# Three of five streamed query-weight blocks made resident, and the opening of the expert phase reordered, in a two-block transformer kernel

## The chip, the cores and the metric

The kernel is one program on one core of a Trainium2 chip. The metric is the device time of one execution in microseconds (us). A profile's clock starts at 0 with its span; all places below are on that clock.

## The reference

A first block (gated mixing, feed-forward, gated embedding) runs ahead of two layers. Layer 0 mixes by retention, layer 1 by latent attention. Each layer ends in a product-key expert step. For 256 tokens, 8 heads and 16 chosen experts per head, it fetches a row of `u` and a row of `v`:

```python
q = (xb @ w_q).reshape(PEER_TOKEN_BLOCK, PEER_HEADS, 2, PEER_HALF)
s = jnp.einsum('thcd,hckd->thck', q, sub_keys).astype(jnp.float32)
s1, i1 = lax.top_k(s[:, :, 0], PEER_TOPK)
s2, i2 = lax.top_k(s[:, :, 1], PEER_TOPK)
...
top_s, pos = lax.top_k(cand_s, PEER_TOPK)
eidx = jnp.take_along_axis(cand_i, pos, axis=-1)
gate = jax.nn.softmax(top_s, axis=-1).astype(xb.dtype)
h = jax.nn.gelu(jnp.einsum('thkd,td->thk', u[eidx], xb), approximate=False)
return jnp.einsum('thk,thkd->td', gate * h, v[eidx])
```

Around it stand `h = layer_norm_2(DN_ALPHA * h + mix, ...)` and `h = layer_norm_2(DN_ALPHA * h + ffn, ...)`. All numbers are float32.

## The kernel before

Every engine has a program written out by hand, tied to the others by semaphores. Weights pass through `w_ring`, four slots of 1 MB; SyncE (SP) sends block b when TensorE has left the slot (`send`, L438; semaphores `w_free`, `w_full`). Four PSUM banks `acc` go round as a ring (`Turns`); four more, `aux`, hold long sums.

**Expert phase** (`peer`, `experts`). The 256 tokens are two tiles of 128. A tile has 8 units (heads) of 16 slots. For each of the 256 slots of a layer GpSimd (POOL) starts one indirect DMA (a *gather*, L1233) of 1 MB: 128 rows of `u` and `v`, 8 KB each, into one of 8 rows of buffer `G`. The rows are the arena's first 64 places. VectorE (DVE) multiplies the `u` half with the tokens (`slot_dots`, L2213), ScalarE (ACT) makes a diagonal of gelu times gate (`slot_weights`, L1497 and L1500), and TensorE (PE) adds the weighted `v` half to `aux` (`weigh_slot`, L975). That frees the row (`slot_free`), and the gather eight slots later may start. DVE's search for the next units' experts is cut into 16 pieces that stand between the dot products.

**Queries.** The queries of heads 0 to 2 are computed ahead of the phase from weights held on chip (`early_step`, L898; third head in `X1W`). Those of heads 3 to 7 are computed in tile 0's units 0 to 4, one step of 16 beside each slot (`query_step`, L985), from the five blocks `peer_q0` (`peer_q1` in layer 1) of the stream. SP holds back the blocks behind them until all dot products of layer 0 are done.

**Opening of the phase.** PE ends the mixer's projection of tile 0 (`project`, L828; residual L833). DVE normalises it (`mixer_norm(0)`: statistics L2245 on both halves, L2255, L2267). PE turns the tokens (L885), makes the early queries and scores (L898, L908, L875) with single products of tile 1's projection between them, then does the rest of that projection. DVE searches head 0 (`first_search`), does ten pieces for unit 1, then `mixer_norm(1)`. Gathers 0 to 3 start when head 0's first eight experts are known. The other rows of `G` overlie the mixer's output and two held blocks of its weights, so gather 4 waits for `projected`, the end of tile 1's projection:

```python
if par == 0 and s == RING // 2:
    pool.wait_ge(projected, TT * (layer + 1))
```

**Elsewhere.** `pairs(X1, KT, 8)` of `ret_qk` makes the retention's queries and keys from `X1`, which DVE writes in four pairs of tiles (`ple_gated` counts them, L1947 and L1948) and reports as a whole (`input_ready`, L1950). The first rotation by DVE (L1990, L1991) frees the ring's first bank. The retention norm goes head by head: DVE `group_norm(e)` (L2029 to L2034), PE `turn(e)` (L812), ACT `gain_heads(e)`, DVE `gate_heads(e)` (L2041). At a layer's end DVE takes the statistics of the output (`output_piece`, L2245) after the last slot is weighed. At the mixer's end in layer 1 ACT loads 1 MB of row vectors (`MIX1`).

## Time and profile before

| | us |
|---|---|
| median of 3 runs | 2290.41 (2289.93 to 2290.5) |
| the profiled execution's own time | 2290.45 |
| its span | 2288.7 |
| PE / DVE / ACT / POOL busy | 2075.2 / 1432.6 / 696.0 / 717.1 |

The span is split as follows: first block up to some 598, retention up to 838, experts of layer 0 up to 1498, latent attention up to 1620, experts of layer 1 up to the end. PE's busy time counts modelled ends of pipelined products, so a busy PE isn't by itself the bound; what waits last in a stage is.

### The profile page before, as it was taken

How to read it: one execution, taken by the hardware profiler on the slowest of the kernel's cores; microseconds unless marked ns; L12 is line 12 of the kernel's file. 1: busy time of each engine (PE TensorE's matmuls, PEld its weight loads, DVE VectorE, ACT ScalarE, POOL GpSimd, SP SyncE). 2: the span in 40 equal slices, each digit the busy share in tenths (PEclk: the TensorE clock that was granted, in tenths of full speed). 3: DMA queues.
4: the chain of work that ended last, by engine and by line, in shares of the span. 5: the costliest groups of instructions: out<-in, count | busy, mean ns of one | idle time of the engine just before them, and what ended most of it. 6: DMA issues, size and time to landing. Idle time of an engine off the chain costs nothing.

```text
span 2288.7 us, 21585 instructions
## 1 busy us (share of the span) xinstructions
PE 2075.2 (91%) x6098; PEld 1096.6 (48%) x6098; DVE 1432.6 (63%) x3234; ACT 696.0 (30%) x1510; POOL 717.1 (31%) x627
## 2 busy tenths in 40 slices
PE   9999999999999999999887778899999988887876
PEld 8854464455867655444332222266544444232222
DVE  3989856665551346666667676532666666666674
ACT  1113102111200214344443434423334344433442
POOL 1253420000000014445554444300244555444442
PEclk9999999999999999999999999999999999999999
DMA  6445443444445259999999999962799999999997
GB/s 229 147 156 184 166 147 135 176 167 164 172 163 221 81 188 397 421 422 421 422 422 421 422 422 422 422 260 95 295 421 421 421 422 422 421 422 422 422 422 313
DMA packets 98441, 703.05 MB, mean 307 GB/s; under 512 B 11136, under 2 KB 11648, under 8 KB 13248
## 3 DMA queue, kind: packets, MB, share of 16 engines
q0 software_dynamic: 73856, 537.17, 56.5%
q1 hardware_dynamic: 20880, 147.33, 17.9%
q10 hardware_dynamic: 3632, 17.63, 2.0%
q8 instruction: 40, 0.66, 0.1%
q14 instruction: 33, 0.27, 0.0%
HBM read 700.51 MB, written 1.05 MB: 307 GB/s over the span
## 4 chain that ended last, share of the span: by engine, by line
PE 42%; DMA 32%; issue 5%; ACT 5%; DVE 3%; POOL 1%; POOLq 0%; DVEq 0%; ACTq 0%
DMA arena<-uv,expert_index 32%; PE aux L975 12%; PE acc L553 10%; PE acc L518 6%; PE aux L518 4%; PE aux L828 4%; PE acc L898 2%; PE acc L985 1%; ACT arena L1497 1%; ACT arena L1500 1%; ACT L1497 1%; ACT L1489 1%; DVE arena L2213 1%; POOL arena L1233 1%; PE acc L875 0%
## 5 line engine op out<-in xcount | busy, mean ns | idle before, releaser
L975 PE MATMUL aux<-arena 128*128 128x512 f32 x2048 | 1007.6, 620 | 185.5 <-ACT arena L1500 181.2
L1233 POOL DMA_INDIRECT arena<-uv,expert_index x512 | 603.7, 1179 | 987.5 <-PE aux L975 596.6
L2213 DVE SCALAR_TENSOR_TENSOR arena<-arena 128x1024 f32<-128x1024 f32 x512 | 633.5, 1237 | 426.4 <-DMA arena<-uv,expert_index 425.9
L975 PEld LDWEIGHTS aux<-arena 128*128 128x128 f32 x2048 | 366.7, 192 | 725.5 <-ACT arena L1500 439.0
L1497 ACT ACTIVATE arena<-ident,dots 128x128 f32<-128x128 f32 x512 | 205.2, 401 | 704.1 <-DVE arena L2213 701.8
L553 PE MATMUL acc<-x,w_ring 128*128 128x256 f32 x1264 | 279.4, 384 | 5.1 <-DVEq L1950 2.7
L553 PEld LDWEIGHTS acc<-x,w_ring 128*128 128x128 f32 x1264 | 243.3, 193 | 40.3 <-issue 3.3
L1500 ACT ACTIVATE arena<-arena,gate 128x128 f32<-128x128 f32 x512 | 205.4, 401 | 17.1
L1704 DVE TENSOR_TENSOR first_query_weights<-w_ring 128x1024 f32<-128x1024 f32 (+1 forms) x67 | 80.8, 1206 | 92.5 <-PE aux L518 81.8
L518 PE MATMUL acc<-first_query_weights,arena 128*128 128x512 f32 (+1 forms) x268 | 133.6, 580 | 0.1
L1746 DVE SCALAR_TENSOR_TENSOR arena<-arena,channel_vectors (+1 forms) x240 | 108.5, 530 | 0.2
L985 PE MATMUL acc<-x,w_ring 128*128 128x256 f32 x320 | 92.6, 379 | 0.0
L985 PEld LDWEIGHTS acc<-x,w_ring 128*128 128x128 f32 x320 | 60.2, 190 | 65.9 <-issue 65.1
L1205 POOL IOTA arena<- 128x512 int32 x1 | 0.6, 558 | 286.3 <-DVEq L1950 286.3
L518 PE MATMUL acc<-w_ring,x 128*128 128x512 f32 (+1 forms) x176 | 86.4, 573 | 0.9 <-issue 0.9
L518 PE MATMUL aux<-first_query_weights,arena 128*128 128x512 f32 (+1 forms) x180 | 86.5, 583 | 0.0
L518 PEld LDWEIGHTS acc<-first_query_weights,arena 128*128 128x128 f32 x268 | 50.7, 190 | 61.5 <-issue 58.1
L1319 ACT ACTIVATE arena<-acc 128x512 f32<-128x512 f32 (+1 forms) x15 | 8.7, 583 | 218.8 <-PE acc L518 218.8
L828 PE MATMUL aux<-w_ring,arena 128*128 128x512 f32 x160 | 71.5, 592 | 0.0
L518 PE MATMUL aux<-w_ring,arena 128*128 128x512 f32 (+1 forms) x134 | 66.7, 579 | 0.0
L1256 ACT ACTIVATE arena<-acc 128x512 f32<-128x512 f32 (+1 forms) x47 | 27.7, 593 | 126.7 <-PE acc L553 121.1
L553 PE MATMUL acc<-arena,w_ring 128*128 128x256 f32 x296 | 64.6, 379 | 0.0
(325 smaller groups left out, 1821.9 us busy)
## 6 DMA issues: line engine op xcount, KB each, us to landing
w_ring<-stream SPq DMA_DIRECT2D x139, 1024.0 KB, 4.8
arena<-uv,expert_index POOLq DMA_INDIRECT x512, 14.9
first_query_weights<-first_heads ACTq DMA_DIRECT2D x4, 1024.0 KB, 8.7
row_vectors<-rows ACTq DMA_DIRECT2D x3, 1024.0 KB, 12.1
scratch<-keys ACTq DMA_DIRECT2D x2, 1024.0 KB, 6.3
arena<-ret_out_held ACTq DMA_DIRECT2D x2, 1024.0 KB, 15.4
x<-first_heads ACTq DMA_DIRECT2D x2, 1024.0 KB, 4.8
arena<-rows ACTq DMA_DIRECT2D x1, 1024.0 KB, 4.8
```

The lines of the kernel that those rows point to most:

```text
L518: last = nc.tensor.matmul(SEVEN[q][:, 0:w], operands[q][0], operands[q][1], start=(j == 0), stop=(j == steps - 1))
L553: last = nc.tensor.matmul(ring.bank()[:, half * S:(half + 1) * S], w[:, 0, :], x[:, k, :], start=(k == 0), stop=(k == kt - 1))
L828: return nc.tensor.matmul(AUX[2 * tt + c][:, :], x[:, k, tt * P:(tt + 1) * P], w, start=(k == 0) if start is None else start, stop=stop)
L898: last = nc.tensor.matmul(ring.bank()[:, 0:2 * P], X0[:, k, tt * P:(tt + 1) * P], early_weights(head)[:, 2 * k:2 * k + 2, :].rearrange("p ...
L975: last = nc.tensor.matmul(AUX[2 * tt + c][:, :], DG[:, slot, :], G[:, row(slot), D + c * 512:D + (c + 1) * 512], start=False, stop=closes)
L985: last = nc.tensor.matmul(ring.bank()[:, half * S:(half + 1) * S], w[:, 0, :], X0[:, k, :], start=(k == 0), stop=(k == KT - 1))
L1233: pool.indirect_dma_start(G[:, row(s), :], None, uv, bass.IndirectOffsetOnAxis(ap=EIDX[:, par, s:s + 1], axis=0),).then_inc(gathered[s % R ...
L1497: link(nc.scalar.activation(DG[:, slot, :], IDENT[:, :], ACT.Gelu, scale=HD[:, slot:slot + 1]))
L1500: nc.scalar.activation(DG[:, slot, :], DG[:, slot, :], ACT.Copy, scale=GT[:, par, s:s + 1]).then_inc(diag_ready, 1)
L1704: link(v.tensor_tensor(t13, x[:, w:3 * w], x[:, 0:2 * w], ALU.subtract))
L1746: chain.step(v.scalar_tensor_tensor(CV[:, j + c, :], at, w, CV[:, j + c, :], ALU.mult, ALU.add))
L2213: v.scalar_tensor_tensor(G[:, row(slot), 0:D], G[:, row(slot), 0:D], 1.0, HTM[:, tt, :], ALU.mult, ALU.mult, accum_out=HD[:, slot:slot + 1 ...
```

## The change

It has six parts.

1. Weights of heads 3, 4, 5 leave the stream and become `RESIDENT_W`, three 1 MB regions of the arena. ACT loads them behind `gain_heads(3)` in layer 0 and at the end of attention in layer 1. `peer_q0` and `peer_q1` keep two blocks each. To make room, `QT` holds one head's queries, and `PTT`, `OM`, `MIX1` and the rotation tables move.
2. The rows of `G` are taken in an order of their own for each layer. In layer 0 gathers 4 and 5 wait for two points inside tile 1's projection (`rows_left`) and gathers 6 and 7 for its end; the projection takes tile 1's products in another order. In layer 1 gathers 4 and 5 wait for nothing more, gather 6 for `projected`, gather 7 for the end of `mixer_norm(1)`.
3. The first four slots (`FIRST`) are taken ahead: dot products before `mixer_norm(1)` on DVE, diagonals before the norm's root on ACT, sums before the third early query on PE. Unit 0's query steps and search pieces shift to the other slots.
4. Statistics of the first half are taken while PE still works on the second, in `mixer_norm(0)` and in the output norm of tile 1.
5. The first `ret_qk` product waits for `X1` by pairs of tiles.
6. `group_norm(2)` stands ahead of `gate_heads(0)`.

```diff
+RESIDENT = 3
+FIRST = 4
...
-... ("peer_q0", 5), ... ("peer_q1", 5)]
+... ("peer_q0", HEADS - EARLY - RESIDENT), ... ("peer_q1", HEADS - EARLY - RESIDENT)]
...
-        QT = region(80, 16)
+        QT = region(80, 2)
+        RESIDENT_W = [region(at, TILES, P) for at in (72, 82, 90)]
...
-        def row(s):
-            return (s + 2) % RING
+        def row(layer, s):
+            return s if layer else (2, 3, 4, 5, 7, 0, 1, 6)[s]
...
-            need_input()
-            loop(pairs, 2, X1, KT, 8)
+            def need_gated(k):
+                if k % 2 == 0:
+                    pe.wait_ge(ple_gated, k // 2 + 1)
+            n["inp"] += 1
+            loop(pairs, 2, X1, KT, 8, need_gated)
...
+                        if kt == 16 and (c, k) in ((1, 15), (0, 3)):
+                            last.then_inc(rows_left, 1)
...
+                for s in range(FIRST):
+                    weigh_slot(layer, 0, s, layer * (PEER_SLOTS + 1) + 1 + s + 1)
                 pe.wait_ge(third_loaded, 16 * (layer + 1))
...
+                    if tt and closes and c == 0:
+                        last.then_inc(half_weighed, 1)
...
-                w, slot = tile(None)
+                if u < RESIDENT:
+                    if s == 0:
+                        pe.wait_ge(resident_loaded[u], 16 * (layer + 1))
+                    w, slot = RESIDENT_W[u][:, s:s + 1, :], None
+                else:
+                    w, slot = tile(None)
...
-                 [(1, k) for k in range(2, 8)] + [(0, k) for k in range(8)] + [(1, k) for k in range(8, 16)])
+                 [(1, k) for k in range(2, 16)] + [(0, k) for k in range(8)])
...
-                            if par == 0 and s == RING // 2:
+                            if par == 0 and layer == 0 and s in (4, 5):
+                                pool.wait_ge(rows_left, s - 3)
+                            if par == 0 and s == RING - 2:
                                 pool.wait_ge(projected, TT * (layer + 1))
+                            if par == 0 and layer and s == RING - 1:
+                                pool.wait_ge(tokens_ready, 8)
...
             gain_heads(3)
+            for j in range(RESIDENT):
+                load_resident(0, j)
...
+                    load_resident(1, 0)
+            load_resident(1, 1)
+            load_resident(1, 2)
             peer(1)
...
+            group_norm(2)
             gate_heads(0).then_inc(heads_gated, 1)
-            group_norm(2)
...
+                for s in range(FIRST):
+                    slot_dots(0, 0, s, None)
                 mixer_norm(1)
...
+                def statistics(tt, first_half, all_there):
+                    (first_half or all_there)()
+                    v.bn_stats(BN[:, 0, :], AUX[2 * tt][:, :])
+                    if first_half:
+                        all_there()
+                    chain.step(v.bn_stats(BN[:, 1, :], AUX[2 * tt + 1][:, :]))
```

PE at the opening of layer 0's expert phase, before. `project` is L828, the residual of tile 0's tokens L956, the third early query L898, a weighed slot L975.

```order
L828 MATMUL aux<-w_ring,arena 128x512 x2
L828 MATMUL aux<-arena 128x512 x8
L828 MATMUL aux<-w_ring,arena 128x512 x8
L956 MATMUL aux<-arena,alpha_ident 128x512 x2
L898 MATMUL acc<-x 128x256 x8
L908 MATMUL acc<-ident,arena 128x128 x2
L875 MATMUL acc<-scratch,arena 128x128 x2
L885 MATMUL acc<-ident,arena 128x128 x8
L966 MATMUL aux<-arena,alpha_ident 128x512 x2
L975 MATMUL aux<-arena 128x512 x2
L985 MATMUL acc<-x,w_ring 128x256
L975 MATMUL aux<-arena 128x512 x2
```

The same place of the change (`project` L843, third early query L913, weighed slots L994, query steps L1011):

```order
L843 MATMUL aux<-w_ring,arena 128x512 x10
L843 MATMUL aux<-arena 128x512 x8
L973 MATMUL aux<-arena,alpha_ident 128x512 x2
L994 MATMUL aux<-arena 128x512 x8
L913 MATMUL acc<-x 128x256 x8
L923 MATMUL acc<-ident,arena 128x128 x2
L890 MATMUL acc<-scratch,arena 128x128 x2
L900 MATMUL acc<-ident,arena 128x128 x8
L985 MATMUL aux<-arena,alpha_ident 128x512 x2
L994 MATMUL aux<-arena 128x512 x2
L1011 MATMUL acc<-x,arena 128x256 x2
L994 MATMUL aux<-arena 128x512 x2
```

Four slots (eight products) now stand ahead of the third early query, and the query steps of the first slots behind it are doubled and read the arena.

DVE at the same place, before: the last operation of unit 1's search pieces, then `mixer_norm(1)`.

```order
L2110 TENSOR_SCALAR minus_top<-top_pairs 128x1
L2245 BN_STATS bn_parts<-aux 128x6 x2
L2249 BN_AGGR mean_var<-bn_parts 128x2
L2251 TENSOR_SCALAR rstd_tokens<-mean_var 128x1
L2255 SCALAR_TENSOR_TENSOR arena<-aux,mean_var,row_vectors 128x512 x2
L2261 RECIPROCAL rstd_tokens<-rstd_tokens 128x1
L2267 SCALAR_TENSOR_TENSOR arena<-arena,rstd_tokens,row_vectors 128x512 x2
```

And in the change:

```order
L2155 TENSOR_SCALAR minus_top<-top_pairs 128x1
L2258 SCALAR_TENSOR_TENSOR arena,dots<-arena 128x1024 x4
L2292 BN_STATS bn_parts<-aux 128x6
L2295 BN_STATS bn_parts<-aux 128x6
L2301 BN_AGGR mean_var<-bn_parts 128x2
L2303 TENSOR_SCALAR rstd_tokens<-mean_var 128x1
L2307 SCALAR_TENSOR_TENSOR arena<-aux,mean_var,row_vectors 128x512 x2
L2313 RECIPROCAL rstd_tokens<-rstd_tokens 128x1
L2319 SCALAR_TENSOR_TENSOR arena<-arena,rstd_tokens,row_vectors 128x512 x2
L2258 SCALAR_TENSOR_TENSOR arena,dots<-arena 128x1024
L2159 TENSOR_SCALAR place_halves<-place_of_pairs 128x16
```

The four dot products of the first slots stand between the pieces and the norm.

ACT at the same place, before: unit 0's exponentials, then the root for `mixer_norm(1)` (L1267) and the third early query's copy.

```order
L1489 ACT_TABLE_LOAD
L1489 ACTIVATE exp_top,exp_sum<-top_pairs,minus_top 128x16
L1267 ACT_TABLE_LOAD
L1267 ACTIVATE rstd_tokens<-rstd_tokens 128x1
L1455 ACTIVATE arena<-acc 128x256
```

And in the change, from the load behind the exponentials to the third early query's copy:

```order
L1536 ACT_TABLE_LOAD
L1536 ACTIVATE arena<-ident,dots 128x128
L1539 ACTIVATE arena<-arena,gate 128x128
L1536 ACTIVATE arena<-ident,dots 128x128
L1539 ACTIVATE arena<-arena,gate 128x128
L1536 ACTIVATE arena<-ident,dots 128x128
L1539 ACTIVATE arena<-arena,gate 128x128
L1536 ACTIVATE arena<-ident,dots 128x128
L1539 ACTIVATE arena<-arena,gate 128x128
L1299 ACT_TABLE_LOAD
L1299 ACTIVATE rstd_tokens<-rstd_tokens 128x1
L1494 ACTIVATE arena<-acc 128x256
```

Four pairs of diagonal operations and one more table load stand ahead of the root, whose own table load now comes behind them.

## Rows read from the trace of the kernel before

**Rows 1.** The page's chain that ended last, shares of the span by line

```profile
DMA arena<-uv,expert_index 32%; PE aux L975 12%; PE acc L553 10%; PE acc L518 6%; PE aux L518 4%; PE aux L828 4%; PE acc L898 2%; PE acc L985 1%; ACT arena L1497 1%; ACT arena L1500 1%; ACT L1497 1%; ACT L1489 1%; DVE arena L2213 1%; POOL arena L1233 1%; PE acc L875 0%
```

**Rows 2.** Stretches: length, busy us per engine, PEclk, DMA share, GB/s

```profile
838.00:839.00 1.00, 1.00 (x5) 0.52 (x4) 0.96 (x5) 0.66 (x2) 0.70 (x2) 1.00 0.00 0
...
839.00:898.00 59.00, 55.34 (x161) 28.79 (x160) 41.32 (x124) 21.70 (x48) 23.25 (x21) 1.00 0.96 379
...
1621.00:1675.00 54.00, 50.19 (x146) 25.94 (x146) 40.75 (x123) 21.88 (x47) 22.78 (x22) 1.00 1.01 415
...
900.00:1490.00 590.00, 502.45 (x1192) 209.95 (x1191) 394.12 (x968) 243.10 (x557) 278.12 (x234) 0.99 1.01 422
```

**Rows 3.** The chain in time order, layer 0: start, us, what

```profile
1479.63 14.80 DMA arena<-uv,expert_index
```

**Rows 4.** SP's queue in time order: start, us, what it issued

```profile
867.25 0.34 SPq L438 DMA_DIRECT2D w_ring<-stream  x1
...
907.67 0.34 SPq L438 DMA_DIRECT2D w_ring<-stream  x1
...
1643.18 0.34 SPq L438 DMA_DIRECT2D w_ring<-stream  x1
```

**Rows 5.** GpSimd's queue, first gathers of layer 0

```profile
837.52 1.17 POOL L1233 DMA_INDIRECT arena<-uv,expert_index  x1 [239.21 <-DVE expert_index L2162]
...
871.40 0.93 POOL L1233 DMA_INDIRECT arena<-uv,expert_index  x1 [2.79 <-PE aux L975]
```

**Rows 6.** SP's queue during the projection of layer 1

```profile
1589.09 0.33 SPq L438 DMA_DIRECT2D w_ring<-stream  x1
```

**Rows 7.** TensorE, layer 0, around the first weighed slots

```profile
853.48 1.88 PE L956 MATMUL aux<-arena,alpha_ident 128*128 128x512 f32 x4
...
855.19 3.62 PE L898 MATMUL acc<-x 128*128 128x256 f32 x16
...
864.83 1.95 PE L975 MATMUL aux<-arena 128*128 128x512 f32 x4 [1.34 <-ACT arena L1500]
...
868.60 1.98 PE L975 MATMUL aux<-arena 128*128 128x512 f32 x4 [1.38 <-ACT arena L1500]
```

**Rows 8.** ScalarE, a table load ahead of the first diagonals

```profile
862.56 1.28 ACT L1497 ACT_TABLE_LOAD   x1
```

**Rows 9.** VectorE, the same places of layer 1

```profile
1631.49 1.28 DVE L2245 BATCH_NORM_STATS2 bn_parts<-aux 128x6 f32<-128x512 f32 x2
...
1634.62 1.41 DVE L2267 SCALAR_TENSOR_TENSOR arena<-arena,rstd_tokens 128x512 f32<-128x512 f32 x2
...
1676.08 1.26 DVE L2213 SCALAR_TENSOR_TENSOR arena<-arena 128x1024 f32<-128x1024 f32 x1 [0.77 <-DMA arena<-uv,expert_index]
```

**Rows 10.** VectorE, same stretch

```profile
848.50 0.13 DVE L2110 TENSOR_SCALAR minus_top<-top_pairs 128x1 f32<-128x1 f32 x1
...
853.68 1.29 DVE L2245 BATCH_NORM_STATS2 bn_parts<-aux 128x6 f32<-128x512 f32 x2 [5.04 <-PE aux L828]
...
901.56 1.23 DVE L2213 SCALAR_TENSOR_TENSOR arena<-arena 128x1024 f32<-128x1024 f32 x1 [1.16 <-DMA arena<-uv,expert_index]
```

**Rows 11.** TensorE, third turn of the retention norm, and first turn of tokens

```profile
782.69 1.09 PE L812 MATMUL acc<-ident,arena 128*128 128x128 f32 x8 [1.56 <-DVE arena L2034]
...
824.92 1.27 PE L885 MATMUL acc<-ident,arena 128*128 128x128 f32 x8 [0.63 <-issue]
```

**Rows 12.** TensorE at the first product of ret_qk

```profile
598.02 57.20 PE L553 MATMUL acc<-x,w_ring 128*128 128x256 f32 x256 [2.67 <-DVEq L1950]
```

**Rows 13.** Two stretches of 3 us, columns as in rows 2

```profile
599.00:602.00 3.00, 3.00 (x9) 2.37 (x8) 0.66 (x2) 1.28 (x1) 0.00 (x0) 0.50 0.13 38
...
1504.00:1507.00 3.00, 3.00 (x8) 2.32 (x7) 0.47 (x2) 0.00 (x0) 0.00 (x0) 0.51 1.01 426
```

**Rows 14.** VectorE, second half of the first rotation

```profile
625.13 0.68 DVE L1991 TENSOR_TENSOR arena<-acc,arena 128x512 f32<-128x512 f32 x1
```

**Rows 15.** TensorE, first turn of the output at the end of layer 0

```profile
1501.69 1.37 PE L1028 MATMUL acc<-ident,arena 128*128 128x128 f32 x8 [3.10 <-DVE arena L2270]
```

120 lines of the change are left out of this document (71 added, 49 removed).

## The prediction

> **What bounds the kernel now.** I read the page's chain first. Its largest share, 32%, is the gathers [rows 1], with the sums they feed behind them; the rest is TensorE's products in the other stages. So two kinds of stage have to be told apart. In the expert phases the next question is what the gathers wait for, and the stretches answer it: from 900 to 1490 the DMA engines are full (share 1.01) at 422 GB/s [rows 2]. A gather of 1.049 MB takes 1.049 / 0.422 = 2.49 us of that. The chain shows 14.80 us from issue to landing [rows 3], which is six such services: a gather spends most of its life in the queue. The phase therefore lasts as long as its bytes, plus the time in which the queue is dry. Both openings show how dry: from 839 to 898 the mean is 379 GB/s, so 59 x (1 - 379/422) = 6.0 us are lost; from 1621 to 1675 it is 415, and 54 x (1 - 415/422) = 0.9 us are lost [rows 2]. Elsewhere (projections, retention, attention) TensorE sets the pace, and what counts is its waits.
>
> The sum is made against the profiled execution, 2290.45 us (span 2288.7 and 1.75 around it), which is within 0.04 us of the median of 2290.41. Smaller differences than 0.2%, 4.6 us, are about what a measurement here can't tell from no change.
>
> **Part 1, three resident blocks a layer.** With five streamed blocks, three of 1 MB are sent while gathers are under way in each layer; in layer 0 the last two at 867.25 and 907.67, in layer 1 the middle one at 1643.18 [rows 4]. They share the full DMA, so each costs 2.49 us of the phase, 3 x 2.49 = 7.5 us a layer. With two streamed blocks the ring takes both before or at the opening, as it takes the first two now, and none is left for later. The resident loads are issued where TensorE projects from weights already there. In layer 0 that is behind ACT's last gain, with the larger part of the projection between it and the first gather at 837.52 [rows 5]: 7.5 us of DMA work have that cover, and without it would push the gathers by as much. In layer 1 cover is thinner. ACT issues `MIX1` and the three loads at about the moment at which SP sends the last block of the projection, 1589.09 [rows 6]. It is sent at the end of the first product and wanted by the eleventh, nine products of 0.86 us later (half of the 1.71 below), so at 1596.8. If SP's block shares the engines evenly with ACT's loads it lands after some 2 x 2.49 + 1.5 = 6.5 us, 1595.6, and nothing waits. If all four loads went first, it would land 4 x 2.49 + 1.5 = 11.5 us later, 1600.6: 4 us. I take 0 and keep 4 for the range. The Trainium skill ("DMA: Bandwidth & Descriptors", section "Queues, rings and completion order") says that each DMA engine goes round robin between the queues it has work for, a packet at a time; by it the block is shared evenly and the wait is 0. No row here shows two such queues at that place.
>
> **Parts 2 and 3, the opening.** For layer 0 I follow the change's order with today's durations. Bytes first move some 1.5 us after POOL's first gather: at 837.52 it starts, and from 838 to 839 nothing moves [rows 5, 2]. Gathers 0 to 7 now all start ahead of the end of the projection or right at it, and gathers 8 to 11 as the first four slots are weighed behind it, four times 855.19 - 853.48 = 1.71 us [rows 7]. With one streamed block among them these are 13 MB: full until 839 + 13 x 2.49 = 871.4. But TensorE now does the four slots, 6.9 us, ahead of the third early query and all behind it. Slot 4 stands where slot 0 stands now, 6.9 us later: 864.83 + 6.9 = 871.7, ended 1.95 later. Slot 5 takes the place of slot 1, 868.60 + 6.9 = 875.5 [rows 7]; the 3.8 us between them are ACT's exponentials with a table load on either side (1.28 each, [rows 8]). POOL's gather follows a slot's end by 0.8 us (870.58 to 871.40, [rows 7, 5]) and its bytes by 1.5 more. So gather 12 moves from 876.0 and gather 13 from 879.8: the queue is dry for 4.6 and 1.3 us. Slots 6 to 8 come every 1.71 + 2 x 0.43 = 2.6 us, about a gather's 2.49, the later ones every 2.15, and the queue fills again. That is 5.9 us lost against 6.0 now. The gain of early rows is given back behind the third early query: 0. Its bounds are the whole 6.0 as a gain and, if gathers that run one at a time take a start-up of 1 us each for four of them, 4 as a loss.
>
> In layer 1, 0.9 us were lost, so there is little to win. Gather 7 now waits for `mixer_norm(1)`, and that stands behind the dot product of gather 3. Four gathers and two blocks, 6 x 2.49 = 14.9, land by about 1637.5, the dot product ends at 1638.7 (today the norm begins at 1631.49, [rows 9]), and the norm takes 1636.03 - 1631.49 = 4.5 us [rows 9] and 0.7 more for the root's table load behind the diagonals: 1643.9. Bytes of gather 7 move from 1645.6. The nine transfers ahead of it end at 1621.3 + 9 x 2.49 = 1643.7. Dry for 1.9 us in place of 0.9, and up to 0.2 of ramp: a loss of 1.2 us, between 0 and 4. Behind it gathers 8 to 11 wait ready, with work until 1645.6 + 12.4 = 1658. The third early query begins when slot 3 is weighed, 1638.7 + 2.9 = 1641.6, and slot 4 comes 864.83 - 855.19 = 9.6 us behind that [rows 7]: it frees its row at 1653, in time. DVE's piece 14 of unit 1 waits for ACT's exponentials, now behind slot 4 in both layers; queued behind it are dot products 7 and later. They have the time that TensorE needs for slots 5 and 6, some 5 us: 0.
>
> **Part 4, statistics by halves.** Two halves take 1.29 us [rows 10], so one comes off each of two ends: 2 x 0.65 = 1.3. At the two beginnings TensorE waits only 0.63 for the tokens [rows 11], since it still adds residuals of the other tile: 0.55 each, 1.1.
>
> **Part 5, pairs of X1.** TensorE waits 2.67 us ahead of `ret_qk` [rows 12], and behind that wait the granted clock is half, 1.2 GHz, from 599 to 602 [rows 13]: 1.5 us are lost in these 3, and I take 1.9 with the edges, so that the 57.20 us of the 256 instructions [rows 12] would be 55.3. The change lets the first six products run in that wait. But the fifth bank needs the first one rotated, and DVE frees it at 625.13 + 0.68 = 625.81 [rows 14], after a chain of its own that begins at the last pair as today. TensorE would be there at 595.35 + 55.3 / 2 = 623.0: 2.8 us of waiting, as long as the one removed, and I expect the clock to fall behind it again. Now the fifth bank begins at 598.02 + 55.3 / 2 + 1.9 = 627.6, then at 625.8 and 1.9 behind itself. Net 0; 1.9 to the good if the clock doesn't fall, and up to 2.5 to the bad if SP's block, sent earlier, gets ahead of the small loads on which DVE's chain waits. The Trainium skill ("TensorE: Matmul & The Clock Gate", section "HAM oscillation — how this bites in real kernels") puts the falls down to TensorE's waits; the trace agrees at both places, and the same may go either way at the end of layer 0, below.
>
> **Part 6, the third norm first.** TensorE's wait of 1.56 [rows 11] goes, but the third gating, which it needs eight products later, ends only with DVE's unbroken chain of norms. Between 0 and 1.56 I take 0.7.
>
> **The sum.** 7.5 + 0 (layer 0), 7.5 - 1.2 (layer 1), 1.3, 1.1, 0, 0.7: 16.9 us less, 2290.45 - 16.9 = 2273.5 us.
>
> **The rivals.**
> *More (0.18).* The clock stays up where a shorter wait stands. At the end of layer 0 TensorE waits 3.10 us [rows 15], half the clock follows from 1504 [rows 13], and halves make that wait 2.45: 1.9 to win, and 1.9 at `ret_qk`; and the openings lose 3 us less than I make them. For it: 2.45 is under the 2.67 that lowered it. Against: not by much. 2273.5 - 6 = 2267.5.
> *Less (0.14).* Gathers 12 to 15 run one at a time, 4 us in layer 0 and 2 in layer 1, or the resident loads hold up SP's last block, 4 us. For it: full cover isn't shown at 1589. About 2280.
> *No change (0.03).* The three blocks ran in the dry time only, and the openings lose as much more. Against it: at 907.67 the DMA was full. 2288.
> *Slower (0.03).* DVE's units 0 and 1 are now straight code, 169 rows more in both layers, that has to be fetched while the gather queue is full. The eight rows hold 8 x 2.49 = 19.9 us of work and the way round takes about 5, so stalls of DVE up to some 14 us cost nothing; beyond 14 + 8.5 us of standstill in each layer the change is slower. Two fetches that each wait a whole landing, 14.80 [rows 3], and 8 more would do it: 2 x (38 - 14) = 48 less 17 of gain, 2321. Nothing in the trace shows DVE's fetches waiting that long.
>
> **How the numbers follow.** The forecast has 0.62, and its own range, from the bounds above taken halfway, is 2270 to 2277.5. The range over the cases reaches into more and less: 2266 to 2280.5. Faster by over 0.2% is all of the first three cases but a little, 0.94; within it 0.03; slower 0.03.
>
> **What the changed profile would show.** Right: over the later expert phases still 422 GB/s, and the nineteenth dot product of layer 0 (901.56 now, [rows 10]) 5 us sooner than the first gather's own shift, with 2.5 more behind it; the seventeenth of layer 1 (1676.08, [rows 9]) about 4 sooner, counted likewise; a dry DMA after some 871. A wait of about 2.8 us inside `ret_qk` with a lowered clock behind it. `mixer_norm(1)` of layer 0 at about 854.5 where it is at 853.68 today behind pieces that end at 848.63 [rows 10]; that of layer 1 some 7 us later. Wrong: a wait of TensorE for a weight block at 1596, DVE standing still in units 0 and 1 without a gather to wait for, or a mean under 420 GB/s between openings and ends.

## The result, and the profile after

The changed kernel takes 2285.49 us (median of 13 runs, 2282.19 to 2287.39) beside 2289.89 for the kernel before (13 runs, 2287.99 to 2291.04): a ratio of 0.9979, 95% interval 0.9972 to 0.9987. That is 4.4 us less; I forecast 16.9 less and a range of 2266 to 2280.5, so the time lies outside it. The profiled execution is the fastest of the 13, 2282.19 with a span of 2280.5: 8.2 us under the span before. The sums below are made for those 8.2; what a second trace has otherwise comes with e1.

The page after, chain and largest groups (columns as in [rows 1] and: busy, mean ns | idle before, releaser):

```profile
DMA arena<-uv,expert_index 29%; PE aux L994 13%; PE acc L563 9%; PE acc L528 6%; PE aux L528 4%; PE aux L843 3%; PE acc L913 2%; PE acc L1011 2%; POOL arena L1265 1%; ACT arena L1536 1%; ACT arena L1539 1%; ACT L1536 1%; ACT L1528 1%; DVE arena L2258 1%; PE acc L890 0%
...
L563 PE MATMUL acc<-x,w_ring 128*128 128x256 f32 x1264 | 276.5, 381 | 7.3 <-DVE arena L2036 4.8
L843 PE MATMUL aux<-w_ring,arena 128*128 128x512 f32 x160 | 71.7, 594 | 1.8 <-DMA w_ring<-stream 1.7
```

The bound is the same as in [rows 1]. But two waits of TensorE are new, 4.8 us in the `ret_qk` products and 1.7 for a block of `w_ring`. The stretches of the expert phases (columns as in [rows 2]):

```profile
839.00:898.00 59.00, 55.77 (x161) 28.98 (x160) 42.51 (x127) 26.54 (x54) 22.66 (x21) 1.00 0.92 363
872.00:877.00 5.00, 4.05 (x12) 2.01 (x11) 3.64 (x12) 4.81 (x11) 1.37 (x1) 1.00 0.33 97
900.00:1484.00 584.00, 501.55 (x1187) 211.72 (x1186) 390.41 (x961) 239.52 (x550) 287.14 (x234) 0.98 1.01 422
...
1618.00:1672.00 54.00, 48.44 (x139) 25.23 (x138) 41.37 (x124) 23.61 (x49) 20.38 (x20) 0.97 0.96 391
1640.00:1645.00 5.00, 4.05 (x23) 3.17 (x22) 4.93 (x10) 1.09 (x3) 3.52 (x3) 1.00 0.54 169
```

Between openings and ends the rate is 422 GB/s as before. The openings move less than in [rows 2]: 363 against 379, 391 against 415. Of the next two stretches of 5 us behind the gap of layer 0, the first moves 305 GB/s and the second 356:

```profile
877.00:882.00 5.00, 5.00 (x17) 2.91 (x16) 5.00 (x19) 2.55 (x7) 2.34 (x2) 1.00 0.86 305
882.00:887.00 5.00, 5.00 (x16) 2.79 (x15) 3.95 (x12) 2.12 (x6) 2.56 (x3) 1.00 0.99 356
```

VectorE and GpSimd at the places of [rows 5, 9, 10], and the last dot product of layer 0:

```profile
837.45 1.17 POOL L1265 DMA_INDIRECT arena<-uv,expert_index  x1 [240.45 <-DVE expert_index L2207]
...
855.19 0.69 DVE L2292 BATCH_NORM_STATS2 bn_parts<-aux 128x6 f32<-128x512 f32 x1
...
898.37 1.23 DVE L2258 SCALAR_TENSOR_TENSOR arena<-arena 128x1024 f32<-128x1024 f32 x1 [1.15 <-DMA arena<-uv,expert_index]
...
1492.09 1.22 DVE L2258 SCALAR_TENSOR_TENSOR arena<-arena 128x1024 f32<-128x1024 f32 x1 [1.23 <-DMA arena<-uv,expert_index]
...
1671.18 1.23 DVE L2258 SCALAR_TENSOR_TENSOR arena<-arena 128x1024 f32<-128x1024 f32 x1 [0.80 <-DMA arena<-uv,expert_index]
```

Counted from the first gather, the nineteenth dot product of layer 0 (898.37) comes 3.1 us sooner than before, where I forecast 5, and the seventeenth of layer 1 (1671.18) 1.5 sooner, where I forecast 4.

From here on a phase is measured from GpSimd's first gather to VectorE's last dot product (number 255), and dot products are counted from 0 in each layer. In us, with the way from dot 25 to dot 255 apart, since all streamed blocks have landed by then in every kernel:

```
kernel                     layer 0: all, to 25, 25 to 255    layer 1: all, to 25, 25 to 255
before                     656.93   84.27   572.66           657.26   81.55   575.71
before again (e5)          657.08   84.07   573.01           657.02   81.28   575.74
changed                    654.64   78.60   576.04           653.02   76.70   576.32
changed again (e1)         654.22   79.04   575.18           653.39   77.42   575.97
no first slots (e2)        655.83   81.51   574.32           651.42   74.91   576.51
gated whole (e3)           653.35   79.22   574.13           652.66   77.09   575.57
loads late (e4)            654.07   79.09   574.98           652.72   77.38   575.34
before, straight (e6)      658.94   84.28   574.66           657.48   81.06   576.42
four straight (e8)         654.98   78.97   576.01           654.53   76.81   577.72
mended (e7)                653.69   79.62   574.07           651.08   74.47   576.61
mended again (e9)          654.39   78.88   575.51           651.21   74.57   576.64
layer 1 looped (e10)       653.68   78.97   574.71           650.57   75.32   575.25
all looped (e11)           654.49   81.02   573.47           649.88   74.32   575.56
small loads early (e12)    653.54   78.56   574.98           651.48   75.94   575.54
```

Layer 0 won 2.3 us and layer 1 4.2. At dot 25 layer 0 was 5.7 ahead; 3.4 of that went again behind it, in single steps. This is one (VectorE; the usual distance is 2.49):

```profile
1188.48 1.23 DVE L2258 SCALAR_TENSOR_TENSOR arena<-arena 128x1024 f32<-128x1024 f32 x1 [1.02 <-DMA arena<-uv,expert_index]
1190.96 1.23 DVE L2258 SCALAR_TENSOR_TENSOR arena<-arena 128x1024 f32<-128x1024 f32 x1 [1.04 <-DMA arena<-uv,expert_index]
1194.40 1.22 DVE L2258 SCALAR_TENSOR_TENSOR arena<-arena 128x1024 f32<-128x1024 f32 x1 [1.81 <-DMA arena<-uv,expert_index]
```

and the DMA queues from 1192 to 1194 (packets, MB, share):

```profile
q0 software_dynamic: 111, 0.79, 97.3%
q14 instruction: 1, 0.01, 1.0%
```

The step is 3.44 - 2.49 = 0.95 us, VectorE waits for a landing, and the DMA as a whole stays full; what is special is one packet of the instruction queue. In the packet records it takes 0.325 us, and one gather packet of 8 KB begins just as it ends and takes 0.968 where others take 0.31. The records don't name the engine; I take this packet to be the next one on the engine of the fetch. A gather lands when the last of 16 engines has its part, so one engine that falls 0.98 behind can move all later landings, while the fifteen others run ahead. The end of layer 0 shows it:

```profile
1486.00:1487.00 1.00, 1.00 (x3) 0.52 (x4) 0.00 (x0) 0.00 (x0) 0.00 (x0) 1.00 0.59 246
1487.00:1488.00 1.00, 0.89 (x3) 0.06 (x1) 0.85 (x1) 0.00 (x0) 0.00 (x0) 1.00 0.30 123
1488.00:1489.00 1.00, 0.00 (x0) 0.00 (x0) 0.39 (x2) 0.55 (x2) 0.00 (x0) 1.00 0.10 41
1489.00:1490.00 1.00, 0.69 (x2) 0.45 (x3) 0.37 (x1) 0.26 (x1) 0.00 (x0) 1.00 0.06 25
```

A share of 0.06 is one engine of sixteen: the last bytes wait for the one that is behind. The last landing comes 7.1 us behind the last full microsecond here (1485) and 3.4 behind it before (1491).

Not every step has this source. In every kernel a second instruction queue fetches 16 KB at a time, 1.02 to 1.11 us each, in layer 0 behind dots 43, 62 and 84 among others (81 in place of 84 in e8). The three steps of layer 0 before the change (1.6 us together) stand at these. From 1014 to 1016 of the kernel before:

```profile
q8 instruction: 1, 0.02, 3.3%
```

The steps behind 237 and 238 of layer 1 come, in every kernel, with the storing of 0.52 MB of output.

TensorE, with VectorE's wait that belongs to the first row, at the places of [rows 12, 14, 15] and in the projection of layer 1:

```profile
606.12 0.17 DVE L2003 TENSOR_SCALAR decay_rates<-decay_rates 128x8 f32<-128x8 f32 x1 [7.73 <-ACT decay_rates L1441]
...
625.67 0.68 DVE L2036 TENSOR_TENSOR arena<-acc,arena 128x512 f32<-128x512 f32 x1
...
626.49 3.78 PE L563 MATMUL acc<-x,w_ring 128*128 128x256 f32 x8 [4.81 <-DVE arena L2036]
...
656.37 1.02 PE L528 MATMUL aux<-first_query_weights,arena 128*128 128x512 f32 x2
...
1498.73 1.37 PE L1056 MATMUL acc<-ident,arena 128*128 128x128 f32 x8 [2.50 <-DVE arena L2322]
...
1593.70 1.55 PE L843 MATMUL aux<-w_ring,arena 128*128 128x512 f32 x3 [1.69 <-DMA w_ring<-stream]
```

`seven_step` (L528) begins 1.3 later than before, where it began at 655.06. The granted clock of two stretches behind such waits:

```profile
627.00:630.00 3.00, 3.00 (x8) 2.36 (x7) 2.90 (x7) 0.00 (x0) 0.00 (x0) 0.50 0.36 82
...
1501.00:1504.00 3.00, 3.00 (x16) 2.64 (x15) 0.51 (x2) 0.00 (x0) 0.00 (x0) 1.00 0.99 421
```

Behind the wait of 4.81 the clock is at 1.2 GHz; behind the 2.50 at the end of layer 0 it stays at 2.4, where [rows 13] had it lowered behind 3.10.

So the 8.2 us are made of: +1.3 at `ret_qk`; -1.4 from there to the tokens; -2.3 layer 0; -0.6 its end; -1.7 attention (84.80 to 83.13, the clock); +1.3 from the projection of layer 1 to its first gather (32.31 to 33.57); -4.2 layer 1; -0.6 its end.

### The profile page after: what moved, and what is told of

Its sections match the earlier page's. It is cut to its first block, busy times and chain, and to the rows that moved or that the text cites. A ratio compares the mean times of both kernels' runs of the same rounds, so it can differ in the third digit from the quotient of the medians.

```text
span 2280.5 us, 21441 instructions
## 1 busy us (share of the span) xinstructions
PE 2070.7 (91%) x6098; PEld 1097.7 (48%) x6098; DVE 1432.4 (63%) x3234; ACT 698.7 (31%) x1512; POOL 722.7 (32%) x627
## 4 chain that ended last, share of the span: by engine, by line
PE 41%; DMA 30%; ACT 5%; issue 5%; DVE 4%; POOL 1%; POOLq 0%; DVEq 0%; ACTq 0%; SPq 0%
DMA arena<-uv,expert_index 29%; PE aux L994 13%; PE acc L563 9%; PE acc L528 6%; PE aux L528 4%; PE aux L843 3%; PE acc L913 2%; PE acc L1011 2%; POOL arena L1265 1%; ACT arena L1536 1%; ACT arena L1539 1%; ACT L1536 1%; ACT L1528 1%; DVE arena L2258 1%; PE acc L890 0%
## 5 line engine op out<-in xcount | busy, mean ns | idle before, releaser
L994 PE MATMUL aux<-arena 128*128 128x512 f32 x2048 | 1006.5, 621 | 181.4 <-ACT arena L1539 177.9
L1265 POOL DMA_INDIRECT arena<-uv,expert_index x512 | 609.2, 1190 | 977.0 <-PE aux L994 575.1
L994 PEld LDWEIGHTS aux<-arena 128*128 128x128 f32 x2048 | 370.0, 193 | 719.0 <-ACT arena L1539 422.4
L563 PE MATMUL acc<-x,w_ring 128*128 128x256 f32 x1264 | 276.5, 381 | 7.3 <-DVE arena L2036 4.8
L563 PEld LDWEIGHTS acc<-x,w_ring 128*128 128x128 f32 x1264 | 241.2, 191 | 41.5 <-issue 5.5
L528 PE MATMUL acc<-first_query_weights,arena 128*128 128x512 f32 (+1 forms) x268 | 133.6, 580 | 0.1
L528 PE MATMUL acc<-w_ring,x 128*128 128x512 f32 (+1 forms) x176 | 86.4, 573 | 0.9 <-issue 0.9
L528 PE MATMUL aux<-first_query_weights,arena 128*128 128x512 f32 (+1 forms) x180 | 86.5, 583 | 0.0
L528 PEld LDWEIGHTS acc<-first_query_weights,arena 128*128 128x128 f32 x268 | 50.7, 190 | 61.5 <-issue 58.1
L843 PE MATMUL aux<-w_ring,arena 128*128 128x512 f32 x160 | 71.7, 594 | 1.8 <-DMA w_ring<-stream 1.7
L528 PE MATMUL aux<-w_ring,arena 128*128 128x512 f32 (+1 forms) x134 | 66.7, 579 | 0.0
L563 PEld LDWEIGHTS acc<-arena,w_ring 128*128 128x128 f32 x296 | 56.1, 190 | 8.7 <-issue 1.0
L1192 POOL TENSOR_TENSOR arena<-arena 128x542 f32<-128x542 f32 (+3 forms) x10 | 33.5, 3346 | 75.2 <-ACT arena L1288 74.5
```

The lines of the kernel that those rows point to most:

```text
L528: last = nc.tensor.matmul(SEVEN[q][:, 0:w], operands[q][0], operands[q][1], start=(j == 0), stop=(j == steps - 1))
L563: last = nc.tensor.matmul(ring.bank()[:, half * S:(half + 1) * S], w[:, 0, :], x[:, k, :], start=(k == 0), stop=(k == kt - 1))
L843: return nc.tensor.matmul(AUX[2 * tt + c][:, :], x[:, k, tt * P:(tt + 1) * P], w, start=(k == 0) if start is None else start, stop=stop)
L994: last = nc.tensor.matmul(AUX[2 * tt + c][:, :], DG[:, slot, :], G[:, row(layer, slot), D + c * 512:D + (c + 1) * 512], start=False, stop= ...
L1265: pool.indirect_dma_start(G[:, row(layer, s % RING), :], None, uv, bass.IndirectOffsetOnAxis(ap=EIDX[:, par, s:s + 1], axis=0),).then_inc( ...
```

## The experiments

**e1, e5: both kernels again.**

> The changed kernel once more, unedited. In its first trace the expert phases keep a spacing of 2.49 us between dot products, broken by single steps of about 0.3 to 1 us: in layer 0 behind dot products 24, 28, 52, 135, 155 and 252 (4.7 us in all from the 18th to the last), in layer 1 behind 299, 319, 402, 487, 493, 494 (4.6 us); in the trace of before 1.6 us in layer 0 and 3.9 in layer 1, without the third streamed block. Each step comes with a packet of the instruction queue. Theory A (instruction fetches): every gather is cut over 16 DMA engines, a fetch takes one of them for 0.3 to 1.1 us, and all later landings wait for the engine that is furthest behind; which engine a fetch falls on changes from run to run. Then the steps stand behind other dot products this time, and their sum is anywhere from 1.5 to 6 us a layer. Theory B (the order): the steps come from the changed schedule; then they stand behind the same dot products with the same sums. By both the median is some 2285.5 us, 4 us under before; A gives a spread of several us between runs.

> The kernel before once more, unedited, for a second trace. In the traces so far the way from dot product 25 to dot product 255 of layer 0 takes 572.7 us before and 574.1 to 576.0 in five traces with the change, always with steps of up to 1 us behind the same dot products, at which a fetch of the instruction queue shows. If the fetches stand where they do because of the program, this trace again has about 572.7 in layer 0 with steps behind 43, 62 and 84, and about 575.7 in layer 1 with steps behind 131, 151, 237 and 238. If they wander, the numbers are others by 1 to 3 us.

e1: 2283.59 us beside 2291.34, ratio 0.9963 (0.995 to 0.9977). On that chip the change gives 7.7 us in place of 4.4. The steps stand behind 24, 52, 135, 155 and 252 in layer 0 and 43, 63, 146, 231, 237 and 238 in layer 1, nearly all as in the first trace; so that they would wander, my theory A of e1, was wrong. In sum they come to 3.7 and 4.3 us. By the packet records the 8 KB fetches stand behind the same dots in both traces (two apart by one dot), and all of these steps, but for 24 of layer 0 and 237 and 238 of layer 1, are at one of 0.325 us or more: theory A is right in the mechanism and B in the place. e5 (2290.18) has 573.01 against 572.66 in layer 0, with one of its three steps (62) where the first trace has it, and 575.74 against 575.71 in layer 1, with all four. Its other two, 0.52 and 0.59 us behind 125 and 226, are at fetches of 0.31 us, which the first trace has at the same dots without a step; and two fetches of 0.326 to 0.333 us behind 137 and 157 make no step in either trace. So a fetch's place is fixed, but whether it costs isn't; that it costs only on an engine that is already as far behind as the others would explain this, and isn't shown. What differs between the runs of one kernel are the sizes (layer 0 from dot 25 on: 574.1 to 576.0 in four traces of the changed order) and places outside the gathers: in e1 `seven_step` begins at 659.00, and the clock falls at the end of layer 0 as before the change (attention 83.88).

**e2: no first slots.**

```diff
-FIRST = 4
+FIRST = 0
```

> The changed kernel with FIRST = 0: nothing is weighed ahead of the third early query; the rows, the resident weights and all else stay. By the model of my prediction the DMA queue is dry for about 7.7 + 1.3 us in place of 5.9 in the opening of layer 0, and by about as much more in layer 1, so this is 3 to 6 us slower than the changed kernel: 2289 to 2291. Rival: the early slots only move the dry time behind the third early query and give nothing; then it is within 1 us of 2285.5, and part 2 of the change is worth nothing. If resident weights alone gave all of the gain seen so far, it could even be faster.

2286.08 us, ratio 0.9979 (0.997 to 0.9988); 2.5 more than e1 beside the same kernel before, where I expected 3 to 6 more, in both layers. The table says what the median can't: to dot 25 the early slots win some 2.5 us in layer 0 (81.51 against 79.0, the mean of the changed kernel, e1, e3 and e4) and lose 2.2 in layer 1 (74.91 against 77.2). Over the whole phases 1.8 are won and 1.5 lost, 0.3 in sum; where the rest of the 2.5 between the medians comes from, the traces don't show. In layer 1 gather 7 waits for `mixer_norm(1)`, which the early dot products put off. It starts 23.90 us behind the first gather (1616.84) in the changed kernel and 16.62 (1619.62) in e2:

```profile
1640.74 1.28 POOL L1265 DMA_INDIRECT arena<-uv,expert_index  x1 [12.80 <-issue]
...
1636.24 1.27 POOL L1265 DMA_INDIRECT arena<-uv,expert_index  x1 [5.54 <-issue]
```

The stretch from 1640 to 1645 above, 169 GB/s, is that wait. In e2 the opening of layer 1 moves 404 GB/s:

```profile
1621.00:1675.00 54.00, 50.33 (x150) 26.76 (x149) 42.22 (x126) 23.67 (x50) 22.95 (x22) 1.00 1.00 404
```

**e3: the gated embedding whole.**

```diff
-            n["inp"] += 1
-            loop(pairs, 2, X1, KT, 8, need_gated)
+            need_input()
+            loop(pairs, 2, X1, KT, 8)
```

> The changed kernel without the waits by pairs of tiles: TensorE waits for the whole gated embedding ahead of the retention queries and keys, as in before. In the trace of the changed kernel seven_step began 1.3 us later than in before (656.37 against 655.06), with a wait of 4.81 at 626.49 for the bank that DVE rotates and 128 products behind it that took 30.05 us. If the pairs are the cause, this kernel is 1.3 us faster than the changed one (2284.2), its wait of about 2.7 stands ahead of the first product, and seven_step begins at about 655.1. Rival: the pairs cost nothing and the 1.3 us are the clock's choice of that run; then no difference.

2282.15 us, ratio 0.9962 (0.9949 to 0.9976). TensorE in its trace:

```profile
598.17 32.17 PE L563 MATMUL acc<-x,w_ring 128*128 128x256 f32 x140 [2.67 <-DVEq L1990]
...
655.21 1.02 PE L528 MATMUL aux<-first_query_weights,arena 128*128 128x512 f32 x2
```

The wait is back at its old place with its old length, and `seven_step` begins at 655.21. Measured from VectorE's last gating (596.25 here, 594.79 in the changed kernel) it is 58.96 us, exactly as before, against 61.58 with the pairs (60.9 in e1, 62.0 in e4): the pairs cost 1.9 to 3.1 us. The median lies 1.4 under e1, which alone would decide nothing.

**e4: resident loads of layer 1 late.**

```diff
                 act.dma_start(X1W, ...).then_inc(third_loaded, 16)
+                for j in range(RESIDENT if layer else 0):
+                    load_resident(1, j)
...
-                    load_resident(1, 0)
...
-            load_resident(1, 1)
-            load_resident(1, 2)
```

> The changed kernel with the three resident loads of layer 1 issued behind the load of the third early query, at about 1604 to 1605, where the trace of the changed kernel shows the DMA engines idle until the first gather at 1616.84. In the changed kernel they are issued at 1582 to 1584, and TensorE waits 1.69 us at 1593.70 for a block of w_ring. If they are what holds that block up, the wait is gone and the layer's projection takes 32.3 us or less to the first gather in place of 33.57: 1.3 to 1.7 us faster than the changed kernel, 2284. The four loads of 1 MB take 10 us and end at about 1615, ahead of the first bytes of the gathers. Rival: the loads run on into the gathers, each by up to 2.5 us: no gain, or slower by up to 2 us.

2284.08 us, ratio 0.997 (0.9958 to 0.9982): no gain over e1. ScalarE's queue and engine, and TensorE:

```profile
1605.33 1.64 ACTq L1480 DMA_DIRECT2D arena<-first_heads  x3
1607.11 1.09 ACT L1520 ACTIVATE x<-acc 128x512 f32<-128x512 f32 x2 [4.28 <-issue]
...
1607.81 1.53 PE L913 MATMUL acc<-first_query_weights,x 128*128 128x256 f32 x6 [1.66 <-issue]
```

The wait for the block is gone (the block lands 4.7 us behind its issue, in the changed kernel 9.2), so the loads had caused it. But issuing three loads takes ScalarE 1.64 us, and its copy of the tokens, for which TensorE waits, stands behind them: 1.66. The wait has moved.

**e6, e8: longer code alone.** In e6 the kernel before, VectorE:

```diff
-                with repeat(dve, HEADS // 2, (chain, 2 * PIECE_STEPS)) as i:
-                    for unit in range(2):
+                unit_dots(0, 0, None)
+                unit_dots(0, 1, None)
+                with repeat(dve, HEADS // 2 - 1, (chain, 2 * PIECE_STEPS)) as i:
+                    for unit in (2, 3):
                         unit_dots(0, unit, i)
```

In e8 units 2 and 3 of the changed kernel are straight code too.

> The kernel before with one thing of the change: VectorE's units 0 and 1 as straight code and the loop over the other six. Instructions, order and bytes are the same, only the program is longer. Theory A (where fetches fall): more code moves the fetches of the instruction queue to other moments and DMA engines; the way from dot product 25 to 255 of layer 0 becomes 574 to 576 us as in the changed kernel, against 572.7, with steps behind 135 and 155: the kernel is 1 to 3 us slower than before, some 2292. Theory B (the order of the change causes the steps, not the length of its code): 572.7 as before, and no difference in the median. My rival Slower, VectorE standing still for fetches, would show here alone and give much more than 3 us.

> The changed kernel with VectorE's units 0 to 3 as straight code instead of 0 and 1: the suspected cost of longer code doubled, nothing else changed. Theory A (where fetches fall): the steps between dot products 25 and 255 stand elsewhere than behind 52, 135, 155 and 252, and their sum in a layer is another than 3.6 +- 1 us, more likely larger. Theory B (order): the same steps at the same places with the same sum. VectorE standing still in units 0 to 3 would show as idle time of it with all gathers landed; I expect none.

e6: 2294.09 us, ratio 1.0015 (1.0006 to 1.0024), 3.3 us slower than before, with the same work in the same order. From dot 25 on layer 0 takes 574.66 (572.66 and 573.01 before) and layer 1 576.42 (575.7), and the steps now stand behind 43, 155 and 252, and in layer 1 behind 43, 63, 146, 231, 237 and 238. All but the first are places of the changed kernel; the first, 1.49 us, is at a 16 KB fetch, which made 0.56 before. The 8 KB fetches of 0.325 us or more behind dot 25 of layer 0 stand behind 28, 52, 135, 155 and 252, as in the changed kernel; before, there are two, behind 137 and 157. The packets of the 8 KB instruction queue during the gathers of layer 0, before and in e6:

```profile
q14 instruction: 9, 0.07, 0.0%
```

```profile
q14 instruction: 11, 0.09, 0.0%
```

The change has 11 as well. e8 (2285.76, one run) has steps behind 81, 133, 153 and 245 where the changed kernel has 52, 135, 155 and 252, and in layer 1 more of them, 577.72 in place of 576.3. Longer code moves and adds fetches, and each can be one engine's delay. From 880 to 1490 VectorE waits for nothing but landings in the traces of the changed kernel, e6 and e8; it never stands still for code. The medians of e6 and the kernel before are 3.3 us apart, the traces 5.2: of these 2.0 lie in layer 0 (1.9 against e5) and 0.2 in layer 1. The rest lies ahead of and between the phases (the trace of e6 is 2 us late at 600 already, where nothing had changed), and I leave it open.

**e7, e9: mended.** e3's edit, the early slots in layer 0 alone, and the resident loads of layer 1 behind ScalarE's copy of the tokens (`FIRST[layer]` stands where `FIRST` is used):

```diff
-FIRST = 4
+FIRST = (4, 0)
...
                 store_tokens(0, 1)
+                for j in range(RESIDENT if layer else 0):
+                    load_resident(1, j)
```

> The changed kernel with three things mended: the gated embedding awaited whole (e3: seven_step 1.2 to 3.8 us earlier), the three resident loads of layer 1 issued behind ACT's store of the tokens at about 1608, where ACT waits for TensorE 3.3 us anyway (e4 took away the wait for the block but put 1.66 us behind ACT's issuing of the loads), and the four early slots in layer 0 alone (without them layer 1 took 651.42 us from first gather to last dot product, against 652.7 to 653.4 with them; layer 0 took 655.8 against 653.4 to 654.6). Expected: 2 + 1.3 + 1.4 = 4.7 us under the changed kernel's 2284 to 2285.5, so about 2279.5. If the loads run into the gathers the 1.3 are lost; if the first slots help only together, the 1.4.

> The mended kernel of e7 unedited, beside the two below on one chip. About 2277, 13.7 us under before; from first gather to last dot product about 653.7 us in layer 0 and 651.1 in layer 1, with the steps behind the same dot products as in e7.

2277.11 us, ratio 0.994 (0.9926 to 0.9953), and on another chip 2278.77, 0.9943 (0.993 to 0.9957). From the projection of layer 1 to its first gather it is 31.63 us, against 33.57 in the change and 32.31 before, without a wait of TensorE: the 1.9 are both the wait for the block and the halves' 0.7. Layer 1 takes 651.1.

**e10, e11: less straight code.** e10 is e7 with units 0 and 1 of layer 1 in the loop again; e11 has `FIRST = (0, 0)` and both layers looped.

> The mended kernel with VectorE's units 0 and 1 of layer 1 back in the loop, where no early slot asks for straight code; layer 0 keeps it. Theory A (fetches, e6: straight code in both layers cost 1.5 to 3.3 us): less code, and the way from dot product 25 to 255 of layer 1 goes from 576.6 to about 575.7, as in the two traces of before; the steps behind 43, 63, 146 and 231 of layer 1 move. 0.5 to 1.5 us faster than e7. If the order is the cause, no difference.

> The mended kernel without early slots in either layer and with both layers' units 0 and 1 looped, as in before: resident weights, halves of the statistics and the rows stay. By theory A layer 0 loses the 1.5 us that early slots gave (e2 against e1, e3, e4) and wins 1.5 to 2 back from the fetches (dot product 25 to 255 in about 572.8), so that parts 2 and 3 together are worth nothing: within 1 us of e10. If the early slots are worth more than the code costs, it is slower by over 1 us; if the fetches cost more than the two traces of e6 and e8 show, faster.

2276.67 us, ratio 0.9939 (0.9926 to 0.9953), and 2277.79, 0.9943 (0.993 to 0.9957), beside 2278.77 for e9. In e10 layer 1 from dot 25 on is 575.25 in place of 576.6, its steps at new places; 0.8 of that is lost again ahead of dot 25. e11 is the nearest measure of the resident blocks, though it keeps the order of rows of part 2; no run changes that alone. In layer 1 its phase takes 649.88, 7.3 us under before, nearly the whole of 7.5; since only 0.9 us were dry there before, at most that much of it can be part 2. In layer 0 it takes 654.49, 2.5 under; to dot 25 it is 3.2. The DMA of its opening in layer 0:

```profile
839.50:898.50 59.00, 55.34 (x160) 28.80 (x160) 41.56 (x125) 22.93 (x50) 21.64 (x21) 1.00 0.87 349
864.50:869.50 5.00, 2.86 (x7) 1.35 (x8) 4.92 (x10) 4.84 (x10) 0.94 (x1) 1.00 0.00 0
```

So 59 x (1 - 349/422) = 10.2 us are lost where it was 6.0: 7.5 less 4.2 is 3.3, and 3.2 are measured. Part 3 (the early slots) with its code is worth 0.1 to 0.8 us in layer 0 (654.39, 653.69 and 653.68 in e9, e7 and e10).

The table also sorts by code. In layer 0 all eleven traces with VectorE's units straight have 574.07 or more from dot 25 on, and all three with the loop (before, e5, e11) 573.47 or less. e11 has its fetches of 0.325 us or more behind 137 and 157 again. In layer 1 there is no such divide: 575.34 to 577.72 straight, 575.25 to 575.74 looped.

**e12: the small loads early.** e10 with the pairs of part 5 back, and:

```diff
             root(RF)
             for s in range(4):
                 evacuate(ACT.Copy, PL[:, 2 * s:2 * s + 2, :])
+            act.dma_start(POSI[:, 0, :], ...).then_inc(pos_loaded, 16)
+            act.dma_start(DC[:, 0, :], ...).then_inc(pos_loaded, 16)
...
             act.wait_ge(ple_gated, 4)
-            act.dma_start(POSI[:, 0, :], ...).then_inc(pos_loaded, 16)
-            act.dma_start(DC[:, 0, :], ...).then_inc(pos_loaded, 16)
```

> The kernel of e10 with the waits by pairs back and ACT's two small loads (positions, decay) issued ahead of the gated embedding's gates, long before VectorE wants them. Theory: in the changed kernel the pairs let SP send its next block of w_ring some 1.5 us ahead of these two loads, they land later (positions 6.0 us behind its issue against 3.8), VectorE's chain begins later behind its last pair (7.73 us of waiting against 5.91), the first bank comes free later, and TensorE waits 4.81 us in the middle of the products, with a lowered clock behind it. With the small loads early that wait of VectorE shrinks by 4 to 6 us, the wait of TensorE in the middle of the products is under 1 us, and the clock stays up: seven_step begins some 256 products of 0.2155 us, 55.2 us, behind TensorE's first product of the retention queries and keys on the gated embedding's half and earlier, at about 649 to 651 where it is 655 to 657 in e3, e7, e9 and e10. Faster than e10 by 4 to 6 us: about 2271 to 2273. Rival: another wait of VectorE (ACT's exponentials and table loads, POOL's iota) stands in its place and the bank comes no earlier; then the pairs cost 1 to 3 us as before: 2278 to 2280.

2271.98 us (2269.74 to 2273.16), ratio 0.9918 (0.9904 to 0.9931): 18 us under before, the fastest kernel here. VectorE, TensorE, and the clock over the second half of the products:

```profile
601.94 0.17 DVE L2002 TENSOR_SCALAR decay_rates<-decay_rates 128x8 f32<-128x8 f32 x1 [2.14 <-ACT decay_rates L1441]
...
584.73 65.99 PE L563 MATMUL acc<-x,w_ring 128*128 128x256 f32 x305
650.56 1.02 PE L528 MATMUL aux<-first_query_weights,arena 128*128 128x512 f32 x2
...
627.00:650.00 23.00, 23.00 (x108) 20.24 (x108) 13.61 (x23) 0.00 (x0) 0.00 (x0) 1.00 0.40 147
```

VectorE waits 2.14 in place of 7.73, TensorE not at all, and the clock stays at 2.4 GHz. `seven_step` begins 4.6 us earlier than in e10 (655.17). The pairs of part 5 are worth something once the loads are out of their way.

## Why the prediction was wrong

**Part 1, 7.5 us a layer: right in layer 1, and priced too high in layer 0.** e11 shows 7.3 in layer 1, with at most 0.9 of part 2 in them. In layer 0 the same kernel gives 3.2 to dot 25: the bytes it removes had been filling a queue that now runs dry, with no byte moved from 864.5 to 869.5. I saw this as a rival (No change) and gave it 0.03.

**Parts 2 and 3, layer 0 at 0: the first step that failed.** The mechanism came as I followed it: slot 4 at 871.62 (I said 871.7), slot 5 at 875.39 (875.5), dry from 872 to 877. But I counted the dry time as two gaps of 5.9 us and let the queue be full behind them. Over the same 59 us it is 59 x (1 - 363/422) = 8.2 against 6.0 before. Gathers that come singly behind the gap run at 305 and 356 GB/s in the two next stretches of 5 us. So 2.2 were lost; of 7.5 there were 5.2 left at dot 25 (84.2 to 79.0, means of two traces and of four; 5.7 in the first trace). This is the same shortfall as in part 1, seen from the other side: 3.2 without the early slots and 2.0 more with them make the same 5.2. My rival Less had gathers that run one at a time, 4 us in layer 0 and 2 in layer 1, or a held-up block; the first came in layer 0 with 2.2, the second with 1.69 (below), and I had given it 0.14. In layer 1 I took 1.2 of loss; it is 54 x (1 - 391/422) = 4.0 less 0.9, 3.1, and e2 names the cause: without the early slots 2.2 come back.

**What had no term: 2.2 us in layer 0 behind dot 25** (572.8 in two traces before, 575.1 in the mean of the changed kernel, e1, e3 and e4; 3.4 between the first traces). In layer 1 it is 0.1 (0.6 between the first traces). e6 shows 1.7 to 2.0 of it with the code's length alone, and e11, looped again, is back at 573.47. In layer 1 the same code cost nothing that the traces can tell. My rival Slower named the right cause, 169 more rows of straight code, and the wrong route: I priced a stall of VectorE, which eight rows of gathers cover, and not a DMA engine held up in the middle of a full queue, which they don't.

**Part 1, resident loads of layer 1 at 0, with 4 kept as a bound: 1.69.** The loads ran first for a while. The DMA queues from 1588 to 1591, SP's (q1) and ScalarE's (q10):

```profile
q1 hardware_dynamic: 80, 0.66, 51.5%
q10 hardware_dynamic: 83, 0.64, 50.3%
```

and from 1585 to 1588, where SP's has nothing though its block was issued at 1584.46:

```profile
q10 hardware_dynamic: 169, 1.16, 95.0%
```

So from 1588 on the engines are shared evenly. The Trainium skill ("DMA: Bandwidth & Descriptors", section "Queues, rings and completion order") has each DMA engine go round robin between the queues it has work for; from 1588 on the trace agrees, 51.5 against 50.3%, and in the 3.5 us ahead of that it doesn't. My 0 failed on those 3.5 us, where I had reckoned 1.5. Why the block's first bytes came so late isn't shown; that the loads held it up is, by e4.

**Part 5 at 0: cost 1.3 between the two traces, 1.9 to 3.1 counted from VectorE's last gating.** The wait in the middle of the products came, as did the lowered clock behind it. But it is 4.81 and not 2.8, since VectorE's chain began later, behind small loads that got there later (positions landed 6.0 us behind their issue, 3.8 before). I had that as a bound, up to 2.5; e12 shows that it decides whether the edit wins or loses. The clock fell behind 4.81, and with neither wait (e12) it didn't. The Trainium skill ("TensorE: Matmul & The Clock Gate", section "HAM oscillation — how this bites in real kernels") puts such falls down to TensorE's waits, and these traces agree.

**Part 4 and part 6: right.** Ends 0.6 and 0.6 (0.65 each forecast). The way from the last values' product to the tokens is 59.64 before and 58.23 in every trace of the change: 1.4 for the third norm and the first beginning, where I had 0.7 + 0.55. The second beginning's 0.55 is hidden by the wait for the block, and shows in e7 as 0.7. The shorter wait at the end of layer 0 kept the clock up in the first trace and won 1.7 that I had only in the rival More; in e1 it fell.

Together, between the first traces: 16.9 less 5.2 (layer 0: 1.8 in the opening, 3.4 behind dot 25), 2.1 (layer 1: 1.5 and 0.6), 1.3 (the pairs), 1.8 (the block of layer 1, 1.3 lost where I had 0.55 won) and 0.1 at the ends; 1.7 (the clock) and 0.1 more on the way to the tokens to the good: 16.9 - 10.5 + 1.8 = 8.2. The median's gain is smaller than that of the trace by 3.8 us: the first trace is of the fastest run. Of its advantage over e1's trace, 3.6 us, 2.6 lie ahead of `seven_step` and 1.2 at the end of layer 0.

## What to carry to other kernels

When bytes are taken out of a full queue, count the gain up to the next moment at which the queue runs dry, and follow the refilling gather by gather, not only the gap. A stage whose landings wait for all DMA engines can pay for anything that holds up one of them, instruction fetches included, so straight code in a loop that is bound by DMA may have a price in DMA time: some 2 us in layer 0 here, none in layer 1. Before letting an engine start earlier, ask which transfer that start triggers and what small load it then overtakes: with the small loads out of the way the same edit went from 2 us lost to 4.6 won.

## What the runs showed of the hardware

Fetches of the program fall at fixed places of it. In a phase of some 655 us they are nine to twelve of 8 KB, most of them 0.31 to 0.34 us long, and seven to nine of 16 KB, 1.02 to 1.11 us long in the full queue. From dot 25 on the fourteen traces have 111 fetches of 8 KB that took 0.325 us or more; each time a gather packet that begins as the fetch ends takes 0.96 to 0.97 us in place of 0.31. Behind 87 of the 90 shorter ones it takes 0.68 or 0.69. A fetch of either length can make a step, as the long one of e1 (0.95 us behind 155) and the short one of e5 (0.59 behind 226), and one of either length can make none. Issuing three loads took ScalarE 1.64 us and held up its next copy, for which TensorE waited 1.66. And a wait of 2.50 us left the clock up in one run, while it fell in the same place in another.
